# Small matmuls between the products of a mixer's projections, and a store later in its queue

## The chip, the cores and the metric

One core of a Trainium2 chip. The metric is the device time of one execution in microseconds; the profile is of one execution of the same program. TensorE is also called PE, VectorE DVE, ScalarE ACT, GpSimd POOL and SyncE SP below.

## What is computed

A trunk layer: a mixer of two recurrent head groups behind one input projection, then routed experts. The sequence has 16 meta tokens and 2048 frames of 1024 channels.

```python
z = (xn @ w_in).astype(F32)
qk_m, v_m, o_m, ig, fg, q_g, k_g, v_g, gate_g, code_g = jnp.split(z, ...)
qk_m = jax.nn.silu(causal_depthwise_conv(qk_m, conv_w, conv_b))
h_m = mlstm_heads(q_m, k_m * (M_HEAD_DIM ** -0.5), v_m, ig + gate_b[0], jax.nn.log_sigmoid(fg + gate_b[1]))
y_m = head_rmsnorm(h_m, m_norm_g) * jax.nn.sigmoid(o_m)
la = jax.nn.log_sigmoid(code_g @ a_w2 + a_b) / G_TAU
h_g = gla_heads(q_g * (G_K_DIM ** -0.5), k_g, v_g, la)
y_g = head_rmsnorm(h_g, g_norm_g) * jax.nn.silu(gate_g)
h = h + jnp.concatenate([y_m, y_g], axis=-1) @ w_out
h = h + hierarchical_moe(rmsnorm(h, norm2_g), ...)
```

## The kernel before

The mixer (mixer_phase, roughly the first 1300 of 2182 us) walks 17 chunks of 128 frames. Chunk 0 stands alone, a hardware loop runs two chunks per turn, the last two are written out. One program per engine, tied by semaphores; the order on each engine is the order in the code. In `mix(c, par)` TensorE works on the recurrence of chunk c and on the input projection of chunk c+1 in turns.

The projection has seven groups of 512 columns, in this order: k (group 0), q, qkg (query and key of the second head group), o, v, vg, gg. Each is `project(m, g, dst)`: for 8 slices of 128 channels three matmuls with x as the stationary operand and 512 columns of weights moving, x_hi with w_hi, x_hi with w_lo, x_lo with w_hi (L737, L738, L741), 24 wide matmuls in all. Odd groups and even ones write two PSUM banks, 0 and 1. The high parts of the weights stay in SBUF, but for half of gg. The low parts, and that half, are 30 entries of 512 KB per chunk, streamed from DRAM through a ring of five slots (`w_ring`): SP issues the load of entry e+5 when TensorE has used entry e. An entry is a quarter of a group, two slices. gg (L743 to L747 for its first half) takes six entries, 24 to 29; each other group takes four.

In the same queue of SP stand two other transfers of a chunk: the load of x of a later chunk (L388), at entry 4, and the store of y (`store_yT`, L379), at entry 24, which is ahead of the load of entry 29. It waits for `yT_out`, ScalarE's copies (L699) of the transposed y.

Small matmuls stand in blocks between the groups: transposes of z (L755, `t_k`, `t_q`, `t_qkg`), the broadcasts of rows c and winter and three small transposes (L866, L869), k-by-q and the transposes of k (L877, L883), those of ki (L888), the level groups of the second recurrence (L909), the products with the states (L924 to L947), the 24 columns of gates and code (`p_misc`, L816 to L818, 24 matmuls), gates (L824 to L826), the transposes of y (L966), decays (L834) and those of x (L762), in the middle of gg.

The order on TensorE in one mix is: k, q, t_k, broadcasts, t_q, small ones of q, k and ki, qkg, two level groups, t_qkg, o, two level groups, numerators, state update, v, outputs of the second recurrence, misc, vg, gates, transposes of y, decays, gg with the transposes of x in its middle.

Of the kernel before, what the change touches and what calls it, by code (L numbers as in the profile page):

```python
# [48 lines left out]
G_Q, G_QKG, G_O, G_V_, G_VG, G_GG = 1, 2, 3, 4, 5, 6  # L49
W_COLUMNS = [C_QK + M_WIDTH, C_QK, C_QG, C_O, C_V, C_VG, C_GG]  # L50
# [97 lines left out]
def mixer_phase(nc, t, c_all):  # L148
# [4 lines left out]
    with ctx:  # L153
# [172 lines left out]
        def _(sp):  # L326
# [160 lines left out]
        def _(act):  # L487
# [56 lines left out]
            def out_k(m):  # L544
                act.wait_ge(k_T, m + 1)
                nc.scalar.activation(conv_in[:, 4:8, CONV_K - 1:], bank[1][:, :].rearrange("p (a b) -> p a b", a=4),
                                     ACT.Copy).then_inc(k_out, 1)

            def out_q(m):
                act.wait_ge(q_T, m + 1)  # L550
                nc.scalar.activation(conv_in[:, 0:4, CONV_K - 1:], bank[0][:, :].rearrange("p (a b) -> p a b", a=4),
# [50 lines left out]
            out_k(0)  # L602
            split_hi(G_QKG)
            out_q(0)
            split_hi(G_O)
            out_zqkg(0, 0)
            split_hi(G_V_)
            out_qkg(0, 0)
            out_o(0, 0)
# [12 lines left out]
            def mix(c, par):  # L622
# [98 lines left out]
        def _(pe):  # L721
            def project(m, g, dst, places=range(4)):

                for pos in places:
# [8 lines left out]
                    for i in range(2):  # L733
                        k = 2 * QUARTERS[pos] + i
                        first, last = (pos, i) == (0, 0), (pos, i) == (3, 1)
                        if hi is None:
                            nc.tensor.matmul(dst, xhi[:, k, :], hi_w(g, pos, i), start=first, stop=False)  # L737
                            mm = nc.tensor.matmul(dst, xhi[:, k, :], lo_w(g, pos, i), start=False, stop=False)  # L738
                            if i == 1:
                                mm.then_inc(ring_used[lo % RING_W], 1)  # L740
                            mm = nc.tensor.matmul(dst, xlo[:, k, :], hi_w(g, pos, i), start=False, stop=last)  # L741
                        else:
                            nc.tensor.matmul(dst, xlo[:, k, :], hi_w(g, pos, i), start=first, stop=False)  # L743
                            mm = nc.tensor.matmul(dst, xhi[:, k, :], hi_w(g, pos, i), start=False, stop=False)
                            if i == 1:
                                mm.then_inc(ring_used[hi % RING_W], 1)
                            mm = nc.tensor.matmul(dst, xhi[:, k, :], lo_w(g, pos, i), start=False, stop=False)  # L747
                            if i == 1:
                                mm.then_inc(ring_used[lo % RING_W], 1)
# [31 lines left out]
            def p_qkg(m):  # L781
                pe.wait_ge(q_out, m + 1)
                project(m, G_QKG, bank[0][:, :]).then_inc(qkg_ready, 1)
# [4 lines left out]

            def p_o(m):
                pe.wait_ge(k_out, m + 1)  # L790
                project(m, G_O, bank[1][:, :]).then_inc(o_ready, 1)
# [5 lines left out]
            def p_vg(m):  # L797
                pe.wait_ge(o_out, m + 1)
                project(m, G_VG, bank[1][:, :]).then_inc(vg_ready, 1)
# [9 lines left out]

            def p_misc(m):  # L810
                if isinstance(m, int) and m == 0:
                    pe.wait_ge(misc_lo_done, 1)
                wait(pe, c_done, m)
                dst = bank[4][:, 0:MISC]
                for k in range(KT):
                    nc.tensor.matmul(dst, xhi[:, k, :], misc_hi[:, k, :], start=(k == 0), stop=False)  # L816
                    nc.tensor.matmul(dst, xhi[:, k, :], misc_lo[:, k, :], start=False, stop=False)
                    mm = nc.tensor.matmul(dst, xlo[:, k, :], misc_hi[:, k, :], start=False, stop=(k == KT - 1))  # L818
                mm.then_inc(misc_ready, 1)
# [23 lines left out]
            for f in (p_k, p_q, t_k, t_q, p_qkg, t_qkg, p_o, p_v, p_misc, p_vg):  # L843
                f(0)
# [7 lines left out]
            def mix(c, par):  # L852
# [6 lines left out]
                pe.wait_ge(rows_exp, c + 1)  # L859
                pe.wait_ge(gx_ready, c + 1)  # L860
                wait(pe, yT_out, c)
                pe.wait_ge(split_ready, c + 1)
                for b, row in ((6, "c"), (7, "winter")):
                    for h in range(M_HEADS):
                        for i, half in enumerate(("_hi", "_lo")):
                            nc.tensor.matmul(bank[b][:, h * P:(h + 1) * P], sel[:, h, :], split[row + half][:, :],  # L866
                                             start=(i == 0), stop=(i == 1))
                for i, r in enumerate(("a", "floor", "wk")):
                    mm = nc.tensor.transpose(bank[5][:, 2 * P + 4 * i:2 * P + 4 * i + 4], rows[r][:, :],  # L869
                                             ident[0:M_HEADS, 0:M_HEADS])  # L870
                mm.then_inc(bc_ready, 1)
                if not last:
                    t_q(c + 1)

                pe.wait_ge(qkT_ready, c + 1)
                for h in range(M_HEADS):
                    mm = nc.tensor.matmul(bank[4][:, h * P:(h + 1) * P], qkT[:, M_HEADS + h, :], qkT[:, h, :],  # L877
                                          start=True, stop=True)
                mm.then_inc(st_ready, 1)
                if not last:  # L880
                    pe.wait_ge(xlo_ready, c * 2 + 4)
                for h in range(M_HEADS):
                    mm = nc.tensor.transpose(bank[2][:, h * P:(h + 1) * P], qkT[:, M_HEADS + h, :], ident[:, :])  # L883
                mm.then_inc(kT_ready, 1)
                pe.wait_ge(qi_ready, c + 1)
                pe.wait_ge(cols_ready, c + 1)
                for j in range(2):
                    mm = nc.tensor.transpose(bank[5][:, j * P:(j + 1) * P], ki[:, j, :], ident[:, :])  # L888
                mm.then_inc(kgt_ready, 1)
                if not last:  # L890
                    p_qkg(c + 1)
# [6 lines left out]
                for g, (levels, banks) in enumerate(level_groups(c)):  # L898
                    if g >= 2:
# [11 lines left out]
                    if g == 1 and not last:  # L911
                        t_qkg(c + 1)
                        p_o(c + 1)
                if level_groups(c):
                    pe.wait_ge(lvl_done, len(LEVEL_GROUPS) - 1)
                else:
                    t_qkg(c + 1)
                    p_o(c + 1)
# [31 lines left out]
                if not last:  # L950
                    p_misc(c + 1)
                    p_vg(c + 1)
                    gates(c + 1, nxt)
# [18 lines left out]
                else:  # L972
                    decays(c + 1)
# [6 lines left out]
        def _(v):  # L980
# [100 lines left out]
            for g in (0, G_Q, G_QKG, G_O):  # L1081
# [17 lines left out]
            def mix(c, par):  # L1099
# [31 lines left out]
                for i, half in enumerate(LEVELS):  # L1131
# [5 lines left out]
                    if i < len(LEVELS) - 1:  # L1137
# [8 lines left out]
                                        cmask[:, :].unsqueeze(1).to_broadcast([P, M_HEADS, P]), ALU.add).then_inc(em_in, 1)  # L1146
                w4 = bank[7][:, :].rearrange("p (a b) -> p a b", a=4)
# [9 lines left out]
                v.wait_ge(ediff_ready, c + 1)  # L1157
                for i, half in enumerate(LEVELS):
                    for side, src in ((0, kg), (1, qg)):
                        xv = xl[:, i, :, :].rearrange("p j (b h r) -> p j b h r", h=2, r=half)[:, :, :, side, :]  # L1160
                        sv = src[par][:, :, :].rearrange("p j (b h r) -> p j b h r", h=2, r=half)[:, :, :, side, :]
                        e = nc.vector.tensor_tensor(xv, xv, sv, ALU.mult)
                        if (i, side) != (len(LEVELS) - 1, 1):
                            step(e)
                e.then_inc(xl_ready, 1)
# [841 lines left out]
```

## Time and profile before

| | us |
|---|---|
| median of 3 runs | 2182.41 |
| lowest, highest | 2179.84, 2183.77 |
| the profiled execution | 2183.89 |
| its span | 2182.1 |
| PE busy, of the span | 1946.4 (89%) |
| DVE busy | 931.2 (43%) |
| ACT busy | 620.8 (28%) |

The page divides the span in 40 slices. Waits and timelines name a line of the kernel and what was written from what; an idle time stands in brackets with what ended it. Matmuls are pipelined: two rows overlap, and the distance of their starts is the cost of one.

### The profile page before, as it was taken

How to read it: one execution, taken by the hardware profiler on the slowest of the kernel's cores; microseconds unless marked ns; L12 is line 12 of the kernel's file. 1: busy time of each engine (PE TensorE's matmuls, PEld its weight loads, DVE VectorE, ACT ScalarE, POOL GpSimd, SP SyncE). 2: the span in 40 equal slices, each digit the busy share in tenths (PEclk: the TensorE clock that was granted, in tenths of full speed). 3: DMA queues.
4: the chain of work that ended last, by engine and by line, in shares of the span. 5: the costliest groups of instructions: out<-in, count | busy, mean ns of one | idle time of the engine just before them, and what ended most of it. 6: DMA issues, size and time to landing. Idle time of an engine off the chain costs nothing. (4 is left out here: it accounts for less than half of the span.)

```text
span 2182.1 us, 29644 instructions
## 1 busy us (share of the span) xinstructions
PE 1946.4 (89%) x9858; PEld 1571.9 (72%) x9859; DVE 931.2 (43%) x2494; ACT 620.8 (28%) x1112; POOL 273.9 (13%) x411
## 2 busy tenths in 40 slices
PE   5799998989999999998989779997699999999990
PEld 4678777877787778777877568886677777777770
DVE  5635554555456545554555553334422222222223
ACT  5533442244234423342334252221011111111113
POOL 3000000000000000000000030001112222222224
PEclk9899989998999899989999879998599999999995
DMA  8966766676667666766676624444669987787748
GB/s 331 376 222 230 262 231 221 218 253 231 221 222 252 238 227 224 252 243 218 210 265 231 213 79 160 154 154 163 232 242 316 358 278 216 247 274 226 246 96 317
DMA packets 135945, 509.98 MB, mean 234 GB/s; under 512 B 18442, under 2 KB 20564, under 8 KB 123620
## 3 DMA queue, kind: packets, MB, share of 16 engines
q1 hardware_dynamic: 121508, 457.08, 57.7%
q0 software_dynamic: 14400, 52.44, 10.0%
q8 instruction: 20, 0.33, 0.1%
q14 instruction: 17, 0.14, 0.0%
HBM read 432.91 MB, written 76.55 MB: 233 GB/s over the span
## 5 line engine op out<-in xcount | busy, mean ns | idle before, releaser
L737 PE MATMUL bank<-w_in_hi,x_hi 128*128 128x512 f32 x884 | 395.3, 447 | 99.3 <-DMA w_ring<-w_split_dram 76.9
L738 PE MATMUL bank<-w_ring,x_hi 128*128 128x512 f32 x884 | 378.4, 428 | 0.0
L741 PE MATMUL bank<-w_in_hi,x_lo 128*128 128x512 f32 x884 | 375.3, 425 | 0.0
L1775 PE MATMUL bank<-region 128*128 x1536 | 342.6, 382 | 5.5 <-DVE region L1915 5.5
L1775 PEld LDWEIGHTS bank<-region 128*128 128x128 f32 x1536 | 294.0, 192 | 66.0 <-issue 28.1
L737 PEld LDWEIGHTS bank<-w_in_hi,x_hi 128*128 128x128 f32 x884 | 188.1, 213 | 150.6 <-DMA w_ring<-w_split_dram 84.3
L741 PEld LDWEIGHTS bank<-w_in_hi,x_lo 128*128 128x128 f32 x884 | 184.5, 209 | 47.0
L738 PEld LDWEIGHTS bank<-w_ring,x_hi 128*128 128x128 f32 x884 | 187.5, 212 | 40.6
L1799 PE MATMUL bank<-region,hidT 128*128 x376 | 173.7, 605 | 0.0
L1923 DVE TENSOR_TENSOR hid<-silu_gate,bank 128x256 f32<-128x256 f32 x48 | 20.2, 421 | 313.0 <-ACT silu_gate L1703 313.0
L464 POOL TENSOR_TENSOR rs<-ms,mhalf 128x8 f32<-128x8 f32 x17 | 28.0, 1647 | 865.0 <-DVE ms L1228 865.0
L1181 DVE COPY_PREDICATED aT<-lmask,bank 128x128 f32<-128x128 uint8 (+1 forms) x256 | 75.3, 355 | 131.0 <-PE bank L909 127.7
L1799 PEld LDWEIGHTS bank<-region,hidT 128*128 128x128 f32 x376 | 67.6, 190 | 70.7 <-issue 67.4
L1071 DVE SCALAR_TENSOR_TENSOR conv_acc<-conv_in,vec,conv_acc 128x128 f32<-128x128 f32 x408 | 111.7, 346 | 1.4 <-DVE conv_acc L1071 0.2
L142 PE MATMUL bank<-w_hi,y_hi 128*128 128x512 f32 x256 | 103.4, 404 | 0.5 <-PEq L153 0.5
L144 PE MATMUL bank<-w_hi,y_lo 128*128 128x512 f32 x256 | 100.3, 392 | 0.0
L1703 ACT ACTIVATE silu_gate<-bank 128x256 f32<-128x256 f32 x48 | 18.4, 384 | 286.8 <-PE bank L1775 286.8
L143 PE MATMUL bank<-w_lo,y_hi 128*128 128x512 f32 x256 | 100.0, 391 | 0.0
L1715 ACT ACTIVATE region<-bank,w_slot_of 128x512 f32<-128x512 f32 x47 | 32.3, 687 | 195.5 <-PE bank L1799 195.5
L1938 DVE TENSOR_SCALAR region<-bank,w_slot_of 128x512 f32<-128x512 f32 x47 | 35.3, 751 | 116.2 <-PE bank L1799 116.2
L1674 POOL DMA_INDIRECT h_dram<-region,cur_y x47 | 75.1, 1598 | 41.8 <-POOL cur_y L1670 38.9
L1011 DVE TENSOR_TENSOR x_lo<-bank,x_hi 128x512 fp32r<-128x512 f32 x34 | 23.4, 691 | 125.1 <-ACT x_hi L500 125.1
(315 smaller groups left out, 3048.0 us busy)
## 6 DMA issues: line engine op xcount, KB each, us to landing
w_ring<-w_split_dram SPq DMA_DIRECT2D x480, 512.0 KB, 4.8
region<-w_gate SPq DMA_DIRECT2D x32, 1024.0 KB, 5.0
region<-w_up SPq DMA_DIRECT2D x32, 1024.0 KB, 7.3
region<-w_down SPq DMA_DIRECT2D x32, 1024.0 KB, 11.9
w_split_dram<-w_ring SPq DMA_DIRECT2D x30, 512.0 KB, 8.0
yT_dram<-conv_tanh SPq DMA_DIRECT2D x17, 512.0 KB, 3.0
x_in<-x SPq DMA_DIRECT2D x16, 512.0 KB, 6.3
yT<-yT_dram SPq DMA_DIRECT2D x16, 512.0 KB, 4.3
```

The source lines that it names most:

```text
L142: nc.tensor.matmul(dst, hi, w_hi[:, k, cols], start=(k == 0), stop=False)
L143: nc.tensor.matmul(dst, hi, w_lo[:, k, cols], start=False, stop=False)
L144: mm = nc.tensor.matmul(dst, lo, w_hi[:, k, cols], start=False, stop=(k == KT - 1))
L737: nc.tensor.matmul(dst, xhi[:, k, :], hi_w(g, pos, i), start=first, stop=False)
L738: mm = nc.tensor.matmul(dst, xhi[:, k, :], lo_w(g, pos, i), start=False, stop=False)
L741: mm = nc.tensor.matmul(dst, xlo[:, k, :], hi_w(g, pos, i), start=False, stop=last)
L1071: e = nc.vector.scalar_tensor_tensor(acc[:, i, :], src, w, acc[:, i, :], ALU.mult, ALU.add)
L1181: e = nc.vector.copy_predicated(dst, mask, src)
L1674: pool.indirect_dma_start(h_rows, bass.IndirectOffsetOnAxis(ap=cur_y[1 - p][:, 0:1], axis=0), yb[1 - p], None, compute_op=ALU.add).then_in ...
L1775: mm = nc.tensor.matmul(bank[2 + p][:, i * D_EXPERT:(i + 1) * D_EXPERT], xT[p][:, k, :], w, start=(k == 0), stop=(k == KT - 1))
L1799: mm = nc.tensor.matmul(bank[5 + half][:, :], hidT[:, i, :], w.rearrange("p o f -> p (o f)"), start=(i == 0), stop=(i == 1))
L1938: TS(yb[1 - p][:, 512:], bank[6][:, :], w_slot_of[:, bass.ds(b - 1, 1)], None, ALU.mult).then_inc(yb_out, 1)
```

## The change

- o is projected ahead of qkg (the groups' numbers are exchanged, so the ring's order follows). The 16 broadcasts and three small transposes stand between the matmuls of o, from the ninth on, two at a time behind the 21st to 23rd.
- The first half of qkg has the ten small steps of ki, k and k-by-q between its matmuls; the second half comes behind the first two level groups, and t_qkg behind the fourth.
- misc's 24 narrow matmuls stand between those of vg.
- `gates` comes behind the transposes of y, not ahead of them.
- z of keys and of queries is transposed into bank 4, so t_q waits for k's copy (`k_out`), and o no longer does. 
- ScalarE copies k before it takes z of q, and takes o and q behind the exponential of xl. DVE multiplies xl ahead of qs and kw.
- The store of y stands at entry 27, behind the loads of entries 29, 0 and 1 and ahead of that of entry 2.

No arithmetic is added or removed. The core of the diff:

```diff
-G_Q, G_QKG, G_O, G_V_, G_VG, G_GG = 1, 2, 3, 4, 5, 6
-W_COLUMNS = [C_QK + M_WIDTH, C_QK, C_QG, C_O, C_V, C_VG, C_GG]
+G_Q, G_O, G_QKG, G_V_, G_VG, G_GG = 1, 2, 3, 4, 5, 6
+W_COLUMNS = [C_QK + M_WIDTH, C_QK, C_O, C_QG, C_V, C_VG, C_GG]
...
-                    if e == lo_entry(G_VG, 3) + 1:
+                    if e == lo_entry(G_GG, 1):
                         store_yT()
...
                 if not last:
+                    out_k(c + 1)
                     out_zq(c + 1, nxt)
-                    out_k(c + 1)
-                    out_q(c + 1)
                 act.wait_ge(diff_ready, c + 1)
...
+                if not last:
+                    out_o(c + 1, nxt)
+                    out_q(c + 1)
...
                     out_zqkg(c + 1, nxt)
                     out_qkg(c + 1, nxt)
-                    out_o(c + 1, nxt)
...
+                        for j, (x_part, w_part, used) in enumerate(terms):
+                            mm = nc.tensor.matmul(dst, x_part[:, k, :], w_part(g, pos, i), start=first and j == 0,
+                                                  stop=last and j == 2)
+                            if i == 1 and used is not None:
+                                mm.then_inc(ring_used[used % RING_W], 1)
+                            n += 1
+                            if between is not None and not (last and j == 2):
+                                between(n)
...
             def t_k(m):
                 pe.wait_ge(zk_out, m + 1)
-                z_T(1).then_inc(k_T, 1)
+                wait(pe, gates_x, m)
+                z_T(4).then_inc(k_T, 1)
 
             def t_q(m):
                 pe.wait_ge(zq_out, m + 1)
-                z_T(0).then_inc(q_T, 1)
...
+                pe.wait_ge(k_out, m + 1)
+                z_T(4).then_inc(q_T, 1)
...
+                def narrow(n):
+                    k, x_part, w_part = terms[n - 1]
+                    mm = nc.tensor.matmul(dst, x_part[:, k, :], w_part[:, k, :], start=(n == 1), stop=(n == len(terms)))
+                    if n == len(terms):
+                        mm.then_inc(misc_ready, 1)
+
+                narrow(1)
+                project(m, G_VG, bank[1][:, :], between=lambda n: narrow(n + 1)).then_inc(vg_ready, 1)
...
-            for f in (p_k, p_q, t_k, t_q, p_qkg, t_qkg, p_o, p_v, p_misc, p_vg):
+            for f in (p_k, p_q, t_k, t_q, p_o, p_qkg, t_qkg, p_v, p_vg):
                 f(0)
...
+                    def with_o(n):
+                        if 8 < n <= 20:
+                            broadcasts(n - 9)
+                        elif n > 20:
+                            broadcasts(2 * n - 30)
+                            broadcasts(2 * n - 29)
+
+                    def with_qkg(n):
+                        if n > 2:
+                            small(n - 3)
+
+                    p_o(c + 1, with_o)
+                    broadcasts(18)
                     t_q(c + 1)
...
+                    p_qkg(c + 1, range(2), with_qkg)
 
                 pe.wait_ge(xl_ready, c + 1)
-                pe.wait_ge(em_in, c + 1)
-                pe.wait_ge(qs_ready, c + 1)
                 pe.wait_ge(khat_out, c + 1)
...
                     if g == 1 and not last:
-                        t_qkg(c + 1)
-                        p_o(c + 1)
+                        p_qkg(c + 1, range(2, 4))
...
+                if not last:
                     t_qkg(c + 1)
-                    p_o(c + 1)
...
                 if not last:
-                    p_misc(c + 1)
                     p_vg(c + 1)
-                    gates(c + 1, nxt)
...
                 else:
+                    gates(c + 1, nxt)
                     decays(c + 1)
...
+                v.wait_ge(ediff_ready, c + 1)
+                for i, half in enumerate(LEVELS):
+                    for side, src in ((0, kg), (1, qg)):
...
+                e.then_inc(xl_ready, 1)
                 w4 = bank[7][:, :].rearrange("p (a b) -> p a b", a=4)
                 step(nc.vector.tensor_copy(dec[:, :], w4[:, :, P - 1]))
```

`broadcasts(i)` issues the i-th of the 16 broadcasts and three transposes, `small(i)` the i-th of two transposes of ki, four of k and four products of k by q; each carries at its first step the waits that its block had. `small(6)`, the first product into bank 4, also waits for ScalarE's copy of the next chunk's queries out of that bank (`q_out`).

## Rows read from the trace of the kernel before

**Rows 1.** The page, part 2: granted clock in 40 slices of the span.

```profile
PEclk9899989998999899989999879998599999999995
```

**Rows 2.** Waits of TensorE: who waited, for whom, us in total, times, longest.

```profile
PE bank L737 <- DMA w_ring<-w_split_dram: 76.9, 17, 5.2
...
PE bank L737 <- ACT conv_in L551: 6.7, 1, 6.7
```

**Rows 3.** Timeline of TensorE: start, us, line, work, in brackets the wait before.

```profile
160.42 0.80 PE L737 MATMUL bank<-w_in_hi,x_hi 128*128 128x512 f32 x1 [4.32 <-DMA w_ring<-w_split_dram]
...
656.01 0.50 PE L743 MATMUL bank<-w_ring,x_lo 128*128 128x512 f32 x1
...
659.24 1.04 PE L762 MATMUL bank<-ident,x_in 128*128 128x128 f32 x8
660.03 0.48 PE L737 MATMUL bank<-w_in_hi,x_hi 128*128 128x512 f32 x1
...
666.15 0.79 PE L737 MATMUL bank<-w_in_hi,x_hi 128*128 128x512 f32 x1 [4.48 <-DMA w_ring<-w_split_dram]
...
1238.81 0.79 PE L737 MATMUL bank<-w_in_hi,x_hi 128*128 128x512 f32 x1 [4.71 <-DMA w_ring<-w_split_dram]
```

**Rows 4.** Windows: length, busy of PE, PEld, DVE, ACT, POOL, then PEclk, DMA share, GB/s.

```profile
594.18:666.15 71.97, 66.89 (x368) 55.06 (x368) 37.75 (x121) 25.27 (x46) 2.57 (x4) 0.90 0.67 231
160.42:1238.81 1078.39, 999.87 (x5513) 824.26 (x5513) 565.39 (x1814) 378.54 (x688) 37.65 (x57) 0.91 0.67 233
612.07:614.54 2.47, 2.47 (x16) 2.47 (x15) 2.26 (x8) 2.24 (x3) 0.00 (x0) 0.58 0.83 340
612.46:615.88 3.42, 3.42 (x15) 3.23 (x15) 2.52 (x7) 3.39 (x3) 0.00 (x0) 0.50 0.49 201
646.60:650.01 3.41, 3.41 (x11) 2.83 (x11) 2.71 (x5) 0.28 (x1) 0.22 (x1) 0.50 0.00 0
663.66:670.49 6.83, 4.34 (x10) 3.47 (x11) 0.68 (x1) 1.30 (x2) 0.00 (x0) 0.50 0.99 365
```

**Rows 5.** Timeline of SP from 655 to 672.

```profile
660.90 0.34 SPq L379 DMA_DIRECT2D yT_dram<-conv_tanh  x1
661.29 10.00 SPq L351 DMA_DIRECT2D w_ring<-w_split_dram  x7
```

**Rows 6.** DMA issues in windows 616.5:616.9, 604.7:609.2, 660.8:661.3: KB, us to landing.

```profile
w_ring<-w_split_dram SPq DMA_DIRECT2D x1, 512.0 KB, 3.3
...
w_ring<-w_split_dram SPq DMA_DIRECT2D x4, 512.0 KB, 6.7
...
w_ring<-w_split_dram SPq DMA_DIRECT2D x1, 512.0 KB, 4.8
```

**Rows 7.** Timeline of TensorE: wide matmuls in a row, then narrow ones.

```profile
638.64 0.40 PE L737 MATMUL bank<-w_in_hi,x_hi 128*128 128x512 f32 x1
638.87 0.40 PE L738 MATMUL bank<-w_ring,x_hi 128*128 128x512 f32 x1
...
645.27 0.26 PE L817 MATMUL bank<-w_misc_lo,x_hi 128*128 128x24 f32 x1
645.38 0.26 PE L818 MATMUL bank<-w_misc_hi,x_lo 128*128 128x24 f32 x1
```

**Rows 8.** Timeline: hand-overs between TensorE, DVE and ACT.

```profile
654.40 1.04 PE L966 MATMUL bank<-ident,conv_acc 128*128 128x128 f32 x8
...
654.60 0.28 DVE L1038 COPY codeT<-bank 16x128 f32<-16x128 f32 x1 [5.01 <-PE bank L826]
...
659.52 1.20 ACT L699 ACTIVATE conv_tanh<-bank 128x512 f32<-128x512 f32 x2
...
661.24 0.69 DVE L1011 TENSOR_TENSOR x_lo<-bank,x_hi 128x512 fp32r<-128x512 f32 x1 [0.24 <-ACT x_hi L500]
...
616.21 0.29 DVE L1162 TENSOR_TENSOR xl<-xl,kg 128x128 f32<-128x128 f32 x1 [1.02 <-ACT xl L655]
...
619.05 0.68 DVE L1168 TENSOR_TENSOR pT<-bank,em 128x512 f32<-128x512 f32 x1
```

More of the change, by code:

```diff
@@ L721, in _, with project @@
         def _(pe):
-            def project(m, g, dst, places=range(4)):
+            def project(m, g, dst, places=range(4), between=None):
+                n = 0
                 for pos in places:
@@ L736, in project @@
                         if hi is None:
[L737 to L741, printed above, removed]
-                        else:
[L743 to L749, printed above, removed]
+                            terms = [(xhi, hi_w, None), (xhi, lo_w, lo), (xlo, hi_w, None)]
+                        else:
+                            terms = [(xlo, hi_w, None), (xhi, hi_w, hi), (xhi, lo_w, lo)]
+                        for j, (x_part, w_part, used) in enumerate(terms):
[6 more added lines that the diff above has]
+                                between(n)
                 return mm
@@ L774, in t_k, with p_o, p_qkg @@
                 pe.wait_ge(zk_out, m + 1)
-                z_T(1).then_inc(k_T, 1)
+                wait(pe, gates_x, m)
+                z_T(4).then_inc(k_T, 1)
             def t_q(m):
                 pe.wait_ge(zq_out, m + 1)
-                z_T(0).then_inc(q_T, 1)
-            def p_qkg(m):
-                pe.wait_ge(q_out, m + 1)
-                project(m, G_QKG, bank[0][:, :]).then_inc(qkg_ready, 1)
+                pe.wait_ge(k_out, m + 1)
+                z_T(4).then_inc(q_T, 1)
+            def p_o(m, between=None):
+                project(m, G_O, bank[1][:, :], between=between).then_inc(o_ready, 1)
+            def p_qkg(m, places=range(4), between=None):
+                mm = project(m, G_QKG, bank[0][:, :], places, between)
+                if 3 in places:
+                    mm.then_inc(qkg_ready, 1)
             def t_qkg(m):
@@ L797, in p_vg @@
             def p_vg(m):
+                if isinstance(m, int) and m == 0:
+                    pe.wait_ge(misc_lo_done, 1)
                 pe.wait_ge(o_out, m + 1)
-                project(m, G_VG, bank[1][:, :]).then_inc(vg_ready, 1)
+                wait(pe, c_done, m)
+                dst = bank[4][:, 0:MISC]
+                terms = [(k, x_part, w_part) for k in range(KT)
+                         for x_part, w_part in ((xhi, misc_hi), (xhi, misc_lo), (xlo, misc_hi))]
+                def narrow(n):
[5 more added lines that the diff above has]
+                project(m, G_VG, bank[1][:, :], between=lambda n: narrow(n + 1)).then_inc(vg_ready, 1)
             def p_gg(m, x_T_between=False):
@@ L808, in p_gg @@
                 project(m, G_GG, bank[0][:, :], range(2, 4)).then_inc(gg_ready, 1)
[L810 to L819, printed above, removed]
             def gates(m, par):
@@ L857, in mix @@
                     t_k(c + 1)
[L859 to L872, printed above, removed]
-                    t_q(c + 1)
[L875 to L888, printed above, removed]
@@ L889, in mix, with broadcasts @@
-                mm.then_inc(kgt_ready, 1)
-                if not last:
-                    p_qkg(c + 1)
+                def broadcasts(i):
+                    if i == 0:
+                        pe.wait_ge(rows_exp, c + 1)
+                        pe.wait_ge(gx_ready, c + 1)
+                        wait(pe, yT_out, c)
+                        pe.wait_ge(split_ready, c + 1)
+                    if i < 16:
+                        b, row = ((6, "c"), (7, "winter"))[i // 8]
+                        h, half = i // 2 % 4, i % 2
+                        nc.tensor.matmul(bank[b][:, h * P:(h + 1) * P], sel[:, h, :],
+                                         split[row + ("_hi", "_lo")[half]][:, :], start=(half == 0), stop=(half == 1))
+                    else:
+                        i -= 16
+                        r = rows[("a", "floor", "wk")[i]]
+                        mm = nc.tensor.transpose(bank[5][:, 2 * P + 4 * i:2 * P + 4 * i + 4], r[:, :],
+                                                 ident[0:M_HEADS, 0:M_HEADS])
+                        if i == 2:
+                            mm.then_inc(bc_ready, 1)
@@ new lines, in small @@
+                def small(i):
+                    if i < 2:
+                        if i == 0:
+                            pe.wait_ge(qi_ready, c + 1)
+                            pe.wait_ge(cols_ready, c + 1)
+                        mm = nc.tensor.transpose(bank[5][:, i * P:(i + 1) * P], ki[:, i, :], ident[:, :])
+                        if i == 1:
+                            mm.then_inc(kgt_ready, 1)
+                    elif i < 6:
+                        h = i - 2
+                        if h == 0:
+                            pe.wait_ge(qkT_ready, c + 1)
+                            if not last:
+                                pe.wait_ge(xlo_ready, c * 2 + 4)
+                        mm = nc.tensor.transpose(bank[2][:, h * P:(h + 1) * P], qkT[:, M_HEADS + h, :], ident[:, :])
+                        if h == 3:
+                            mm.then_inc(kT_ready, 1)
+                    else:
+                        h = i - 6
+                        if h == 0 and not last:
+                            pe.wait_ge(q_out, c + 2)
+                        mm = nc.tensor.matmul(bank[4][:, h * P:(h + 1) * P], qkT[:, M_HEADS + h, :], qkT[:, h, :],
+                                              start=True, stop=True)
+                        if h == 3:
+                            mm.then_inc(st_ready, 1)
@@ new lines, in mix @@
+                if last:
+                    for i in range(19):
+                        broadcasts(i)
+                    for i in range(10):
+                        small(i)
+                else:
+                    def with_o(n):
[9 more added lines that the diff above has]
+                    broadcasts(18)
+                    t_q(c + 1)
+                    p_qkg(c + 1, range(2), with_qkg)
@@ L916, in mix @@
                 else:
+                    pe.wait_ge(em_in, c + 1)
+                    pe.wait_ge(qs_ready, c + 1)
+                    p_qkg(c + 1, range(2, 4))
+                if not last:
                     t_qkg(c + 1)
-                    p_o(c + 1)
                 pe.wait_ge(pT_ready, c + 1)
@@ L1080, in _ @@
             x_low(0, 0)
-            for g in (0, G_Q, G_QKG, G_O):
+            for g in (0, G_Q, G_O, G_QKG):
                 split_lo(g)
@@ L1146, in mix @@
                                         cmask[:, :].unsqueeze(1).to_broadcast([P, M_HEADS, P]), ALU.add).then_inc(em_in, 1)
+                v.wait_ge(ediff_ready, c + 1)
+                for i, half in enumerate(LEVELS):
+                    for side, src in ((0, kg), (1, qg)):
+                        xv = xl[:, i, :, :].rearrange("p j (b h r) -> p j b h r", h=2, r=half)[:, :, :, side, :]
+                        sv = src[par][:, :, :].rearrange("p j (b h r) -> p j b h r", h=2, r=half)[:, :, :, side, :]
+                        e = nc.vector.tensor_tensor(xv, xv, sv, ALU.mult)
+                        if (i, side) != (len(LEVELS) - 1, 1):
+                            step(e)
+                e.then_inc(xl_ready, 1)
                 w4 = bank[7][:, :].rearrange("p (a b) -> p a b", a=4)
```

27 lines of the change are left out of this document (9 added, 18 removed).

## The prediction

> **What bounds the kernel now.** I read the page first, then the waits of TensorE, then one chunk on its timeline, then the clock and the ring's transfers in that chunk. On the page the granted clock dips to 8 tenths in every fourth slice or so of the first 22 of 40 [rows 1]: that is the mixer, the only part that changes. The router and experts behind it stay as they are. The waits of TensorE have one large entry: the wide matmuls of a projection wait 76.9 us in 17 waits for a quarter of split weights in the ring [rows 2]. On the timeline these waits come once a chunk: at 160.42, at 666.15 (4.48 us) and at 1238.81, the last of 15 equal periods after the first [rows 3]. So a period is (1238.81 - 160.42) / 15 = 71.89 us; the one I take apart, 594.18 to 666.15, is 71.97 us, 66.89 of them with TensorE busy [rows 4]. The mixer is TensorE's own work plus this stall plus what the low clock adds.
>
> The stall has a plain cause. The store of y leaves SP at 660.90, and the next ring load at 661.29 [rows 5]: the store's wait for yT_out stands in the queue ahead of load 29, the last quarter of the gg product. That load lands 4.8 us after its issue [rows 6], at 666.1, where TensorE goes on.
>
> The clock is at 0.91 over the 15 periods [rows 4]. In the period read there are three stretches at 0.50 (1.2 GHz): 612.46 to 615.88, behind 3 us of transposes and broadcasts; 646.60 to 650.01, behind the 24-column products; and 663.66 to 670.49, which begins inside the stall [rows 4].
>
> **The parts, per period.**
>
> 1. *Store of y behind loads 29, 0 and 1.* Load 29 now goes out when entry 24 has been used. I count from T, the start of the gg product. A wide matmul costs 638.87 - 638.64 = 0.233 us [rows 7], a quarter of six 1.40. Entry 24 is used at about T+1.3, and the fourth quarter needs 29 at T + 3 x 1.40 + 0.79 (the transposes of x, 659.24 to 660.03 [rows 3]) = T+5.0. A lone load lands after 3.3 us [rows 6], so at T+4.6; load 0 follows it by 0.25 us and shares the engines, so I take 4.0 us for 29, a stall of 0.3. yT_out stays where it is: the copies end at 660.72 [rows 8], T+4.7 with T = 656.01 [rows 3]. The store thus leaves at T+4.85 and load 2, now behind it, at T+5.3. Directly behind a store a load took 4.8 us [rows 6]: T+10.1, a little more as load 1 is under way. It is needed in the third quarter of the k product, at T + 6.4 + 2.8 = T+9.2, +0.5 for earlier waits: a stall of 0.8 to 1.8. Behind it the stream of 8 quarters of k and q wants 512 KB each 1.40 us, and four loads in such a stream with the x load among them took 6.7 us to land [rows 6], where a ring of five leaves 5 x 1.40 - 1.3 = 5.7: another 0.5 to 1. Together I put 2.5 us of ring waits (1.0 to 4.5) in place of the measured mean of about 4.7 (4.32, 4.48 and 4.71 in [rows 3]). **-2.2.**
>
> 2. *The low clock after the stall.* 666.15 to 670.49 is 4.34 us at half speed, so 2.17 us lost. Waits of 1 us with work between them should not bring it. **-2.2** (0 to -2.2).
>
> 3. *The 24-column products between the matmuls of vg.* A narrow one costs 645.38 - 645.27 = 0.11 us [rows 7], far over its 24 columns: that is its weight load. Between wide ones, that load can run under the wide before, but the wide behind it has only the narrow's few columns to hide its own load. The exposed 0.11 moves and stays. So 24 + 24 matmuls remain 24 x (0.233 + 0.11) = 8.2 us. The nearest rows are the narrow ones in a row, so the end values are 0.02 (hidden whole) and 0.22 (both loads exposed); I take 0.11, since the sum of a block of small ones and the wides behind it in this period is 0.11 and 0.233 each. What changes is the clock: 646.60 to 650.01 is 3.41 us at half, 1.7 lost, and now each narrow has a wide beside it. **-1.7** (0 to -1.7).
>
> 4. *Broadcasts in o, the small of k, q and ki in the first half of qkg.* The same sum of loads; 612.46 to 615.88 at half loses 1.7. **-1.7** (0 to -1.7). It moves waits, too. The products of xl on DVE stand behind em, as today, and now ahead of qs and kw; but em needs the broadcasts, and these end some 8 us after the k transposes. From the end of gg: k and q 11.2, t_k 0.5, o with 19 small 7.7, so bc_ready at +19.4; cols and em 0.8, xl 619.05 - 616.21 = 2.84 [rows 8], so +23.1. TensorE reaches its wait for xl after t_q 0.5, twelve wides 2.8 and the small ones 1.6 (2.47 at a clock of 0.58 [rows 4]), at +24.3. Cover 1.2 us; were it gone, each us counts in full. ScalarE's exponential of xl, for which DVE waits until 616.21 today [rows 8], 19.2 us behind the end of gg, is covered by the same. qs comes 0.8 us behind xl, while the first level group takes 1.0. **0.**
>
> 5. *Keys and queries transposed into bank 4.* o no longer waits for k's copy out of bank 1, and t_q waits for it instead, 8 us later. Copies of k and q for the first chunk did cost: 6.7 us in one wait [rows 2]. That one can go, while the weights' split behind it holds the prologue, so I count 3 of it once (0 to 6.7).
>
> 6. *gates behind the transposes of y.* Today the transposes of y follow at 654.40, and DVE's copy of the codes ends at 654.88 beneath them [rows 8]. Now TensorE stands at decays with nothing between: 654.88 - 654.40 plus the start, **+0.55**. Queued behind it are la, the logs, and by them yT_out and the high half of x: all keep their distance from T. x_lo is written by 661.93 [rows 8], T+5.9, and k starts at T+6.4 when nothing stalls, so this has 0.5 us of cover.
>
> 7. *qkg in halves around two level groups, t_qkg at the end.* DVE's masks of the first two groups have 2.8 us of wides as cover where they had 6.2, and take 2.1. **0.**
>
> Sum: -2.2 - 2.2 - 1.7 - 1.7 + 0.55 = -7.2 us a period, 15 x 7.2 = 108, plus 4 in the first chunk's shorter period and 3 in the prologue: -115. The profiled execution took 2183.9 us (span 2182.1 and 1.8 around it), 1.5 over the median 2182.4. So **2067 us** as a median.
>
> **Rivals.**
>
> *The small ones bring nothing to the clock* (it falls in other places, as between them). Parts 3 and 4 are lost: -3.8 x 15 - 7, 2118 us. For it speaks that narrow ones in a row did bring it down; against it, that each now stands beside a wide. 17%.
>
> *The loads of the narrow ones hide.* 52 small ones at 0.09 less are 4.7 us a period; the ring, asked for quarters faster, gives 1.7 back. -10.2 x 15 - 7: 2022 us. Against it speaks the wide's own load in part 3. 13%.
> The Trainium skill, TensorE: Matmul & The Clock Gate, Part 2, step 1, has the next tile's weights load while this tile's matmul runs. By that rule read plainly it would be this rival, 2022 us; read with the load buffer holding one set, it is my forecast. The trace shows spacing of 0.11 for the narrow alone and no narrow between wides.
>
> *The ring wait only moves*: load 2 behind the store waits as long as 29 did, 4.5 us. -5.2 x 15 - 7: 2097 us. For it, the store still waits for yT_out in the same queue; against it, the need is 4 us later. 13%.
>
> *Slower: the mixed stretches run at 1.2 GHz.* Place: vg with its 24 (8.2 us), o with 18 (7.6) and the first half of qkg (4.4), 20.2 us a period at full clock. At half the clock they double, less some transitions: about +17.5, less the 7.2 saved, +10.3 a period: 2340 us. It is slower from 41% of these stretches at the low clock on. Against it: they are wides for two thirds of their time. 7%.
>
> **How the numbers follow.** Forecast 50%, own range 2045 to 2092 (ring waits from 1.0 to 4.0 us a period, half of part 2 lost or not). To hold 8 in 10 the range must take in the two rivals above it on the faster side, and half of the hidden loads below: 2028 to 2120. A measurement of this kernel tells some 0.2% (4 us) from no change. Faster by more: 0.91; within it: 0.02; slower: 0.07 (the rival at the low clock).
>
> **What would show it.** Part 1: no wait of 4 us in gg; short ring waits (under 2 us) in the fourth quarter of gg and the third of k, and the store's issue ahead of load 2. Parts 2 to 4: the clock of a period from 0.91 to about 0.99, with narrow and wide together taking 0.34 us. Part 4: no wait of the levels for xl. Part 6: 16 waits of 0.5 us at decays for codeT. A period is then 64.7 us. The prediction is wrong if the clock still drops in vg or o, if narrow plus wide is far from 0.34, or if the ring waits sum to over 4.5 us a chunk.

## The result, and the profile after

The changed kernel takes 2245.53 us in the median (2242.58 to 2253.16, 4 runs) against 2182.03 us: a ratio of 1.0297, 95% interval 1.0269 to 1.0324. It is 63 us slower, where 115 us less were forecast, and lies far outside the range of 2028 to 2120.

First line, busy times and granted clock of the page of the changed kernel (for before, the clock is in [rows 1]):

```profile
span 2244.9 us, 29674 instructions
...
PE 2049.1 (91%) x9858; PEld 1571.3 (70%) x9859; DVE 932.3 (42%) x2494; ACT 620.7 (28%) x1112; POOL 276.8 (12%) x411
...
PEclk9888898989888988998899879999589999999995
```

TensorE is busy for 2049 us of the span where it was 1946 us before, for the same products. Its waits, of the same kernel, from the view of waits (us in total, times, longest us):

```profile
PE bank L745 <- DMA w_ring<-w_split_dram: 27.5, 37, 1.5
...
PE bank L757 <- ACT z L542: 8.4, 2, 7.6
...
PE bank L842 <- DVE codeT L1083: 7.9, 17, 1.9
...
PE bank L757 <- DVE aT L1226: 7.7, 15, 0.5
```

The waits for the ring fell from 76.9 us [rows 2] to 27.5, 1.7 us a chunk: the stall that the prediction read is gone, and the ring costs less than forecast. The new wait at decays is 0.37 us a chunk. So nothing that waits explains the loss; TensorE itself works longer. The period, from the transposes of x of one chunk to those of a chunk 13 later (timeline of the changed kernel):

```profile
166.04 1.03 PE L764 MATMUL bank<-ident,x_in 128*128 128x128 f32 x8
...
1148.97 1.03 PE L764 MATMUL bank<-ident,x_in 128*128 128x128 f32 x8
```

(1148.97 - 166.04) / 13 = 75.61 us, where the sum said 64.7 and the kernel before had 71.89 [rows 3]. Where do 10.9 us sit? Two stretches of interleaved matmuls stand in each chunk. The first is vg with the 24-column products (timeline of TensorE: start, length, line, shapes; L745 is the wide matmul of any group now, L813 the narrow one):

```profile
678.36 0.17 PE L813 MATMUL bank<-w_misc_hi,x_lo 128*128 128x24 f32 x1
678.39 0.48 PE L745 MATMUL bank<-w_in_hi,x_lo 128*128 128x512 f32 x1
678.70 0.17 PE L813 MATMUL bank<-w_misc_hi,x_hi 128*128 128x24 f32 x1
```

A wide and a narrow start 0.34 us apart from the next such two (678.70 - 678.36), as forecast in part 3. The other is o with the broadcasts (L877, 4 partitions), at full clock and, six us on, at half:

```profile
638.20 0.51 PE L745 MATMUL bank<-w_in_hi,x_hi 128*128 128x512 f32 x1
638.64 0.32 PE L877 MATMUL bank<-c_hi,sel 4*128 4x128 f32 x1
638.89 0.50 PE L745 MATMUL bank<-w_ring,x_hi 128*128 128x512 f32 x1
...
644.04 0.80 PE L745 MATMUL bank<-w_ring,x_hi 128*128 128x512 f32 x1
644.76 0.47 PE L877 MATMUL bank<-winter_lo,sel 4*128 4x128 f32 x1
645.16 0.80 PE L745 MATMUL bank<-w_in_hi,x_lo 128*128 128x512 f32 x1
```

Here wide and broadcast take 638.89 - 638.20 = 0.69 us at full clock and 645.16 - 644.04 = 1.12 at half. The weight loads tell why (timeline of the loads alone, PEld):

```profile
638.89 0.19 PEld L745 LDWEIGHTS bank<-w_ring,x_hi 128*128 128x128 f32 x1
639.32 0.18 PEld L877 LDWEIGHTS bank<-c_lo,sel 4*128 4x128 f32 x1 [0.25 <-issue]
639.57 0.19 PEld L745 LDWEIGHTS bank<-w_in_hi,x_lo 128*128 128x128 f32 x1
```

The load for the broadcast starts 0.43 us behind the load of the wide one ahead of it, that is 0.43 us behind that wide matmul's own start at 638.89, well after its 0.23 us of columns and not beneath them. The next wide's load starts 0.25 later. Call the number of partitions of a matmul's operands its height. Between matmuls of one height every load starts with the matmul ahead of it, each 0.23 us; the loads of the kernel before, beside the starts of its wide matmuls at 638.64 and 638.87 [rows 7]:

```profile
638.64 0.19 PEld L738 LDWEIGHTS bank<-w_ring,x_hi 128*128 128x128 f32 x1
638.88 0.19 PEld L741 LDWEIGHTS bank<-w_in_hi,x_lo 128*128 128x128 f32 x1
```

The windows say the rest (columns as in [rows 4]):

```profile
635.90:641.41 5.51, 5.51 (x18) 2.96 (x17) 0.00 (x0) 2.39 (x2) 0.00 (x0) 1.00 0.73 268
641.41:655.06 13.65, 13.65 (x36) 8.66 (x36) 4.26 (x18) 3.11 (x7) 0.00 (x0) 0.50 0.27 89
677.49:685.91 8.42, 8.42 (x50) 7.32 (x49) 4.85 (x11) 0.23 (x2) 1.65 (x1) 1.00 0.52 164
```

vg with its 24 narrow ones keeps the full clock over 8.42 us; o with the broadcasts has it for the first 5.5 us and is then at 0.50 for 13.65 us, into qkg's first half. Half speed over 13.65 us loses 6.8 us, and the broadcasts in their gaps lose 15 x 0.34 = 5.1 us. Less the 0.8 us by which the ring waited shorter than forecast, and 0.2 us at decays, that makes the 10.9 us. (The low stretch is of this chunk; in the others of the loop it takes 11 to 17 us.)

What I missed was in the trace of before. The state products alternate two operands, both on 128 partitions; the outputs of the second recurrence alternate 128 and 64 partitions (L942, L943). Two rows of each, from the timeline of the kernel before; a record with x2 holds two matmuls:

```profile
631.99 0.39 PE L925 MATMUL bank<-c_state,qs_kw 128*128 128x129 f32 x2
632.21 0.39 PE L924 MATMUL bank<-v_aug,pT 128*128 128x129 f32 x2
...
640.35 0.48 PE L943 MATMUL bank<-s_state,qi 64*128 64x128 f32 x2
640.77 0.49 PE L942 MATMUL bank<-vg,aT 128*128 128x128 f32 x2
```

Two matmuls take 632.21 - 631.99 = 0.22 us where nothing changes, and 0.42 us (640.77 - 640.35) where the number of partitions does: 0.20 us for each change.

### The profile page after: what moved, and what is told of

Same layout as the page of the kernel before. It is cut to its first block and busy times, and to the rows that moved or that the text cites. A ratio compares the mean times of both kernels' runs of the same rounds, so it can differ in the third digit from the quotient of the medians.

```text
span 2244.9 us, 29674 instructions
## 1 busy us (share of the span) xinstructions
PE 2049.1 (91%) x9858; PEld 1571.3 (70%) x9859; DVE 932.3 (42%) x2494; ACT 620.7 (28%) x1112; POOL 276.8 (12%) x411
## 5 line engine op out<-in xcount | busy, mean ns | idle before, releaser
L745 PE MATMUL bank<-w_in_hi,x_hi 128*128 128x512 f32 x884 | 414.7, 469 | 46.1 <-DMA w_ring<-w_split_dram 27.5
L745 PE MATMUL bank<-w_ring,x_hi 128*128 128x512 f32 x1020 | 442.4, 445 | 0.0
L745 PE MATMUL bank<-w_in_hi,x_lo 128*128 128x512 f32 x884 | 399.3, 452 | 0.0
L745 PEld LDWEIGHTS bank<-w_in_hi,x_hi 128*128 128x128 f32 x884 | 178.8, 202 | 116.9 <-issue 30.5
L745 PEld LDWEIGHTS bank<-w_ring,x_hi 128*128 128x128 f32 x1020 | 204.8, 201 | 45.4 <-issue 4.0
L745 PEld LDWEIGHTS bank<-w_in_hi,x_lo 128*128 128x128 f32 x884 | 177.8, 201 | 46.2 <-issue 3.1
L1968 DVE TENSOR_TENSOR hid<-silu_gate,bank 128x256 f32<-128x256 f32 x48 | 20.2, 421 | 313.0 <-ACT silu_gate L1748 313.0
L1226 DVE COPY_PREDICATED aT<-lmask,bank 128x128 f32<-128x128 uint8 (+1 forms) x256 | 75.3, 354 | 54.6 <-PE bank L953 51.4
```

Source lines behind the costliest of these rows:

```text
L745: mm = nc.tensor.matmul(dst, x_part[:, k, :], w_part(g, pos, i), start=first and j == 0, stop=last and j == 2)
L1226: e = nc.vector.copy_predicated(dst, mask, src)
```

## The experiments

All are compared with the kernel before on the same chip; the median of before was 2180.9 to 2182.6 us in them.

**The control, one broadcast per gap.** The changed kernel with

```diff
-                        if 8 < n <= 20:
-                            broadcasts(n - 9)
-                        elif n > 20:
-                            broadcasts(2 * n - 30)
-                            broadcasts(2 * n - 29)
+                        if n >= 8:
+                            broadcasts(n - 8)
...
-                    broadcasts(18)
+                    for i in range(16, 19):
+                        broadcasts(i)
```

> The changed kernel, with the 16 broadcasts one by one behind the 8th to 23rd matmul of o and the three small transposes as a block behind it: the control for the next kernel. Theory A (height): in the changed kernel's trace a wide matmul and a broadcast on 4 partitions take 0.43 + 0.25 = 0.69 us together at full clock, a wide one and a 24-column one on 128 partitions 0.34; so a matmul on another number of partitions than its neighbours' pays for both switches. 16 gaps in place of 15 here: 2250 us (2235 to 2265). Rival B (clock): what costs is the clock that falls as soon as small matmuls stand between wide ones in o, whatever their partitions: also 2245.

Measured: 2269.09 us (ratio 1.0392, 1.0358 to 1.0425). It is 4 us above the range that was expected; its mean clock over the span is 0.902, 0.91 in the changed kernel. Rival B is not told apart by it.

**The same places on 128 partitions.** As the control, and

```diff
-                split[part] = nc.alloc_sbuf_tensor_at(part, [M_HEADS, P], F32R, offset=row_start)
+                split[part] = nc.alloc_sbuf_tensor_at(part, [P, P], F32R, offset=row_start)
...
-        sel = sb("sel", [M_HEADS, M_HEADS, P], F32R)
+        sel = sb("sel", [P, M_HEADS, P], F32R)
...
+            for part in split.values():
+                link(pool.tensor_copy(part[:, :], zeros[:, :]))
-            pool.tensor_copy(sel[:, h, :], ident[0:M_HEADS, h:h + 1].to_broadcast([M_HEADS, P])).then_inc(masks, 1)
+            pool.tensor_copy(sel[:, h, :], ident[:, h:h + 1].to_broadcast([P, P])).then_inc(masks, 1)
```

> The same places, but selector and rows of the 16 broadcasts padded with zeros to 128 partitions, so that all matmuls in o have one height; the sums are the same. Theory A: each pair takes 0.34, the clock stays up in o, and a chunk loses some 10 us of its 75.6: 2085 us (2065 to 2110). Rival B (small ones between wide ones bring the clock down): o keeps a low clock of 13 us or more, 2200 to 2245. Rival C (the change of PSUM bank costs): pairs stay at 0.69, 2245.

Measured: 2071.55 us (ratio 0.9491, 0.9462 to 0.9520), 197 us under the control. Its timeline (the broadcasts are L879 here, the wide ones L747), one broadcast, the wide behind it, the next broadcast, then the granted clock of its page:

```profile
627.12 0.22 PE L879 MATMUL bank<-c_lo,sel 128*128 128x128 f32 x1
627.18 0.45 PE L747 MATMUL bank<-w_ring,x_hi 128*128 128x512 f32 x1
627.46 0.22 PE L879 MATMUL bank<-c_hi,sel 128*128 128x128 f32 x1
```

```profile
PEclk9799999999999999999999799995899999999995
```

The two start 0.34 us apart, and the clock is at 9 tenths or more through the whole loop; B and C fall. The period:

```profile
153.66 1.03 PE L766 MATMUL bank<-ident,x_in 128*128 128x128 f32 x8
...
994.05 1.04 PE L766 MATMUL bank<-ident,x_in 128*128 128x128 f32 x8
```

(994.05 - 153.66) / 13 = 64.65 us. More rows in the operands cost nothing here: 0.34 per two on 128 partitions, as in vg.

**64 partitions.** The same with 64 in place of 128 for `sel` and `split`.

> As k128 with selector and rows padded to 64 partitions only. Theory A (any other height than the neighbours' 128 pays): as with 4 partitions, pairs at 0.69 and a low clock, 2269 us (2240 to 2290). Rival D (only a load of few partitions pays, or its few active rows bring the clock down): 2072 to 2120.

Measured: 2266.54 us (1.0386, 1.0347 to 1.0424). The timeline has

```profile
643.25 0.50 PE L747 MATMUL bank<-w_in_hi,x_hi 128*128 128x512 f32 x1
643.68 0.33 PE L879 MATMUL bank<-c_hi,sel 64*128 64x128 f32 x1
643.93 0.50 PE L747 MATMUL bank<-w_ring,x_hi 128*128 128x512 f32 x1
```

again 643.93 - 643.25 = 0.68 us. So it isn't the few active rows: 64 rows cost as much as four, in time and in the clock. Rival D falls.

**Two per gap, half the gaps.** As the control, with two broadcasts behind each of the 16th to 23rd matmul.

```diff
-                        if n >= 8:
-                            broadcasts(n - 8)
+                        if n >= 16:
+                            broadcasts(2 * n - 32)
+                            broadcasts(2 * n - 31)
```

> 4 partitions again, but two broadcasts in each of 8 gaps behind the 16th to 23rd matmul of o, where k4_same_places has one in each of 16. Theory A (per switch): two matmuls of one height share a switch forth and back, so the cost above k128 (2269 - 2072 = 197 us) falls to a half or less, as the clock has less time to fall: 2120 to 2175. If the cost is per small matmul in a gap: 2269.

Measured: 2177.24 us (10 runs, 0.9970, 0.9948 to 0.9991), 106 of the 197 us above k128, just outside what was expected. One gap:

```profile
619.33 0.49 PE L745 MATMUL bank<-w_ring,x_hi 128*128 128x512 f32 x1
619.76 0.32 PE L877 MATMUL bank<-c_hi,sel 4*128 4x128 f32 x1
619.92 0.27 PE L877 MATMUL bank<-c_lo,sel 4*128 4x128 f32 x1
620.12 0.49 PE L745 MATMUL bank<-w_in_hi,x_lo 128*128 128x512 f32 x1
```

620.12 - 619.33 = 0.79 us; on one height it would be 0.23 + 2 x 0.11 = 0.45. The extra 0.34 is the same for two as for one: the price is per gap, that is per change there and back. The 106 us hold the low clock as well, which lasts shorter here.

**Broadcasts as a block ahead of o.**

```diff
+                    for i in range(19):
+                        broadcasts(i)
-                    p_o(c + 1, with_o)
-                    broadcasts(18)
+                    p_o(c + 1)
```

> The changed kernel with broadcasts and the three transposes as one block ahead of o, as they stood ahead of the small ones before. Theory A: two switches in place of some 30, so o takes 5.7 and the block 2.1; the clock falls behind the block for 3.4 us as it did before, 1.7 lost: 2245 - 15.5 x 9.2 = 2102 us (2085 to 2125). Rival B: the clock also falls less, 2100; this run prices the interleaving of broadcasts as a whole, k128 tells A from B.

Measured: 2073.46 us (0.9505, 0.9473 to 0.9537), 28 us under what was expected and 12 under its range. I had priced the clock at 1.7 us a chunk; a window over the low stretch behind the block:

```profile
627.04:630.45 3.41, 3.41 (x10) 2.66 (x9) 1.26 (x6) 2.37 (x2) 0.00 (x0) 0.50 0.69 251
```

This low stretch comes in about half of the chunks only; the mean clock over the span is 0.951, 0.957 with k128. Interleaving the broadcasts, done on one height, is worth 2 us over the block.

**The 24-column products as a block as well.**

```diff
-                narrow(1)
-                project(m, G_VG, bank[1][:, :], between=lambda n: narrow(n + 1)).then_inc(vg_ready, 1)
+                for n in range(1, 25):
+                    narrow(n)
+                project(m, G_VG, bank[1][:, :]).then_inc(vg_ready, 1)
```

> As block_before_o, with the 24-column products as a block ahead of vg as well. The sum of loads is the same by block or by turns (24 x 0.34 = 8.3 either way); what is left is the clock, which was at half for 3.4 us behind that block in the kernel before: 1.7 us a chunk, 2073 + 26 = 2100 us (2080 to 2105). If turns hid the narrow loads, it would be 2073 + 15.5 x 2.6 = 2113 or more.

Measured: 2089.88 us (0.9580, 0.9550 to 0.9610): 16 us over block_before_o. The turns in vg are worth those 16 us, by the clock; the loads did not hide, since two take 0.34 as in the rows of vg above.

**The store alone, on the kernel before.**

```diff
-                    if e == lo_entry(G_VG, 3) + 1:
+                    if e == lo_entry(G_GG, 1):
```

> The kernel before, with the store of y at entry 27 and nothing else. The wait of 4.7 us a chunk falls to the 1.8 that the changed kernel shows, and the low clock behind it (2.2 us lost) goes: 2182 - 15.5 x 5.0 = 2105 us (2095 to 2125). If instead the wait only moves to load 2 of the next chunk: 2160 to 2182.

Measured: 2090.80 us (0.9595, 0.9554 to 0.9637), 91 us less by one line, 14 more than expected and 4 beyond its range. TensorE's waits for the ring, and a window over the small matmuls of q, k and ki and the first wide ones of qkg, which were at 0.50 in the kernel before from 612.46 to 615.88 [rows 4]:

```profile
PE bank L737 <- DMA w_ring<-w_split_dram: 22.3, 31, 2.4
```

```profile
633.83:637.25 3.42, 3.42 (x25) 3.07 (x24) 2.06 (x6) 3.19 (x3) 0.00 (x0) 1.00 0.51 207
```

The waits give 76.9 - 22.3 = 54.6 us of the 91; the rest goes with the clock, 0.911 over the span before and 0.940 now. And the clock rises in more places than behind the stall: at the small matmuls of q, k and ki, behind the broadcasts, it is under full in 14 of the 17 chunks of the kernel before and in 5 with the store moved, though TensorE's order is the same. The low stretch that part 4 of the prediction meant to win by placing the broadcasts thus goes for the most part with the store. Why, no run shows.

So 91 of the 111 us that k128 gains come from the queue of SP. The steps between the kernels add up: 1 us from store_only to both_blocks for the rest of the reordering, 16 for the turns in vg, 2 for the broadcasts.

**Fewer changes in the outputs of the second recurrence**, on k128:

```diff
-                for h in range(G_HEADS):
-                    part = slice(G_K * (h % 2), G_K * (h % 2) + G_K)
-                    dst = bank[6 + h % 2][:, (h // 2) * P:(h // 2 + 1) * P]
-                    nc.tensor.matmul(dst, aT[:, h, :], vg[:, h * P:(h + 1) * P], start=True, stop=False)
-                    mm = nc.tensor.matmul(dst, qi[part, h // 2, :], s_st[part, h // 2, :], start=False, stop=True)
+                for j in range(G_HEADS // 2):
+                    for h in (2 * j, 2 * j + 1):
+                        nc.tensor.matmul(bank[6 + h % 2][:, j * P:(j + 1) * P], aT[:, h, :], vg[:, h * P:(h + 1) * P],
+                                         start=True, stop=False)
+                    for h in (2 * j, 2 * j + 1):
+                        part = slice(G_K * (h % 2), G_K * (h % 2) + G_K)
+                        mm = nc.tensor.matmul(bank[6 + h % 2][:, j * P:(j + 1) * P], qi[part, j, :], s_st[part, j, :],
+                                              start=False, stop=True)
```

> k128, and in the outputs of the second recurrence the four steps on 128 partitions and the four on 64 in the order 128, 128, 64, 64, 128, 128, 64, 64, not by turns: 3 changes of height in place of 7. In the trace of before the records that change height stand 0.20 to 0.21 apart, those that don't 0.11, so a change costs about 0.2 us (two records of a step share one change). Theory A: 4 x 0.2 = 0.8 us a chunk of 17, 2072 - 13 = 2058 us (2050 to 2066). If the height isn't it: 2072.

Measured: 2054.38 us (0.9436, 0.9393 to 0.9478), 17 us less than k128, which ran on another chip; the period, 63.63 us ((982.44 - 155.25) / 13, between transposes of x as above), is 1.0 us shorter too. The change lies away from the ring, the wide matmuls and a falling clock (1.00 in both blocks), but it has two effects. The start and the end of the block by turns in k128, then the block in pairs:

```profile
652.51 0.38 PE L988 MATMUL bank<-vg,aT 128*128 128x128 f32 x2
...
655.74 1.13 PE L993 MATMUL bank<-vg,khat 128*128 128x256 f32 x4
```

```profile
646.29 0.61 PE L987 MATMUL bank<-vg,aT 128*128 128x128 f32 x4
646.83 0.49 PE L991 MATMUL bank<-s_state,qi 64*128 64x128 f32 x4
647.25 0.71 PE L987 MATMUL bank<-vg,aT 128*128 128x128 f32 x4
647.89 0.49 PE L991 MATMUL bank<-s_state,qi 64*128 64x128 f32 x4
648.32 1.13 PE L996 MATMUL bank<-vg,khat 128*128 128x256 f32 x4
```

The block takes 648.32 - 646.29 = 2.03 us, where by turns it took 655.74 - 652.51 = 3.23: 1.2 us less, and not the 0.8 of four changes at 0.20. Four matmuls on 128 partitions behind a change take 0.64 us (647.89 - 647.25), which is 4 x 0.11 + 0.20. Four on 64 take only 0.42 (647.25 - 646.83), which leaves 0.055 each beside the change. In pairs one head's matmuls on partitions 0 to 63 stand beside the next one's on 64 to 127, as in the level groups, where 32 matmuls by turns on the two halves take 622.91 - 620.92 = 1.99 us, 0.06 each (kernel before):

```profile
620.92 2.06 PE L909 MATMUL bank<-xl 64*128 64x128 f32 x32
```

So about 0.8 us of the 1.2 are the changes, and 0.4 are eight matmuls at half their price, by this reading; no run has one without the other.

**The store one step later still**, on that version: `e == lo_entry(G_GG, 3)`.

> k128_outputs_paired with the store of y at entry 29, behind loads 2 and 3 of the next chunk as well. If the 1.9 us of ring waits a chunk that are left come from load 2 standing behind the store's wait for yT_out, most of them go: 2054 - 15 x 1.2 = 2036 us. If they come from the ring itself (loads close together behind gg's six entries, the bytes of the store), they stay: 2050 to 2058.

Measured: 2044.63 us (0.9378, 0.9362 to 0.9393), 10 us less, the fastest kernel of the study. Its waits for the ring:

```profile
PE bank L747 <- DMA w_ring<-w_split_dram: 22.5, 31, 3.5
```

That is 22.5 us where it was 29.5: moving the store brought about half of what was expected. Most of the ring waits stay with two more loads ahead of the store, which speaks against its wait as their cause; what they come from was not tried.

**The prologue**: `out_zqkg(0, 0)` ahead of `split_hi(G_V_)`.

> k128_outputs_paired with ScalarE's copy of the first chunk's qkg ahead of its split of v's weights, not behind. The changed kernel's first chunk takes 80.7 us where the kernel before took 75.1, with one wait of 7.6 us of TensorE for this copy. If that order is the cause, 3 to 6 us go: 2050 us. If the split of the weights bounds the prologue anyway: 2054.

Measured: 2054.77 us (0.9417, 0.9401 to 0.9433), no change. On its timeline the wait for z has gone down to 0.78 us, and the next, for the copies behind the split of v's weights, is 6.17 us:

```profile
54.55 0.66 PE L759 MATMUL bank<-ident,z 128*128 128x128 f32 x4 [0.78 <-ACT z L544]
...
61.37 0.80 PE L747 MATMUL bank<-w_in_hi,x_hi 128*128 128x512 f32 x1 [6.17 <-ACT kg L561]
```

In all, the order of ScalarE's copies moves the wait and keeps the time; what makes the changed kernel's first chunk longer stays open.

## Why the prediction was wrong

*The step that failed* is part 4's "the same sum of loads". It took the price of a small matmul from the narrow ones on 128 partitions [rows 7] and gave it to broadcasts on 4. On other partitions than their neighbours' they cost 0.69 us with their wide, not 0.34: 15 gaps x 0.34 = 5.1 us a chunk. The low clock made it worse: the forecast period was short by 10.9 us, and the other 5.8 us of them are 13.65 us of o and qkg at half speed, less what other terms were over. That both go with the height is shown by k128 against its control: with zeros in 124 more rows and the same places, 2071.6 us for 2269.1, 0.34 us for 0.69, and no low clock in o.

*Where the sum was right by luck.* k128's period of 64.65 us is that of the forecast, 64.7, and its time is near 2067, but not every term is. The store with the clock behind it (parts 1 and 2) gave 5.9 us a chunk where 4.4 were forecast, the turns in vg 16 / 15.5 = 1.0 for 1.7, the broadcasts 2 / 15.5 = 0.1 for 1.7: 7.0 in place of 7.8, with errors of both signs.

*Which rival it was.* The slower one, at 7%, named the place and the mechanism in part: mixed stretches at 1.2 GHz, slower from 41% of 20.2 us on. But vg, 8.2 us of these, never fell, and before any fall of the clock the pairs in o already cost double. Its price of 2340 us was too high, and its cause was not the mixing.

*Part 1*: the ring waits became 1.7 us a chunk, not 2.5, and the store leaves with load 2 behind it, as said (timeline of SP, changed kernel):

```profile
683.70 7.77 SPq L351 DMA_DIRECT2D w_ring<-w_split_dram  x5
693.19 0.34 SPq L379 DMA_DIRECT2D yT_dram<-conv_tanh  x1
693.57 9.02 SPq L351 DMA_DIRECT2D w_ring<-w_split_dram  x7
```

The stall was therefore worth more than forecast, as store_only shows by itself (5.9 us a chunk by 91 / 15.5, forecast 4.4): 3.5 in waits by 54.6 / 15.5, forecast 2.2, and 2.4 in clock, which holds the stretch behind the broadcasts too. *Part 2*: no low stretch follows the ring waits, as said. *Part 3*: right in time (0.34) and in the clock; its worth is 16 us, forecast 26. *Part 5*: the 3 us of gain in the prologue didn't come; one wait for the copy out of bank 1 [rows 2] went, and a longer one for the copy of z came (8.4 us in 2 waits, in the waits above). The transposes of x that the changed kernel reaches at 166.04 start at 153.66 in k128: the rest of that lag is the mixed o again. *Part 4* apart from the loads: its 1.7 us of clock were to be had, but mostly by the store. *Part 6*: 0.37 us, forecast 0.55. *Part 7*: the wait for aT stayed 0.5, as before. The levels' wait for xl doesn't appear in the loop: the cover of part 4 held.

*The rule of the skill.* The Trainium skill, TensorE: Matmul & The Clock Gate, Part 2, step 1, has the next tile's weights load while this matmul runs. The traces agree for equal heights (a load each 0.23 us, at the start of the matmul ahead) and disagree where the height changes: there the load starts 0.43 us behind. The same page of the Trainium skill, Part 3, says that a load overlaps matmuls in flight only when the row group differs. Here four rows against 128, which share rows, don't overlap, as it says; 128 against 128 do, against it; and matmuls on the two halves of 64 partitions come 0.06 us apart, as it lets expect. The measurements decide.

## What to carry to other kernels

Price a small matmul between large ones by rows that have the same change of partitions, not by rows of its own block: look for two shapes that alternate, and compare the distance of their starts with that of equal ones. If a change of height costs, pad the small operand with zeros to the height of its neighbours, or group matmuls by height. Try the plain block too: ahead of o it costs 2073 us, where the padded broadcasts between its matmuls cost 2072. And a wait in a transfer queue belongs behind every load that TensorE needs before that wait can end: here one moved line is worth 91 us of 2182. When a forecast comes out, compare its terms with runs that change one thing; two wrong ones can cancel.

## What was not expected of the hardware

A change between 128 and 4 or 64 partitions costs 0.34 us for there and back between wide matmuls, and 0.20 us each way between small ones, with the clock at 1.00 there; the number of rows in the small one makes no difference (4: 2269 us, 64: 2267 us, 128: 2072 us). The granted clock falls to 0.50 where these changes come each 0.69 us, and stays at full where matmuls of one height stand 0.34 us apart in twos, down to 24 columns in every other. Matmuls on 64 partitions, on the lower and upper half by turns, come 0.06 us apart, where those on 128 take 0.11. What in the changes brings the clock down, whether the empty array or something else, was not tried, nor why the clock behind the broadcasts depends on the place of the store.
